# The down bias of a mixture of experts, moved from the expert loop to the end

**Profiler page.** How to read it: one execution, slowest core, us unless ns; L and a number is a source line. 1 busy time by engine, 2 the same in 40 slices (tenths; PEclk the granted TensorE clock), 3 DMA queues, 4 the chain that set the end, 5 groups by cost and what they waited for, 6 DMA issues and landing times. The chain is left out here.

```text
span 1910.4 us, 28484 instructions
## 1 busy us (share of the span) xinstructions
PE 1731.0 (91%) x10507; PEld 1301.9 (68%) x10507; DVE 1462.1 (77%) x1348; ACT 1040.9 (54%) x943; POOL 308.2 (16%) x220
## 2 busy tenths in 40 slices
PE   5999999857978739999999999999999999999991
PEld 2446666426953437888888888888888888888871
DVE  3643444467654538999999999999999999999983
ACT  3112222333312417777777777777777777777760
POOL 0000000005001010322222222222222222222110
PEclk7999999668988859999999999999999999999996
DMA  9584111210023188999999999999999999999944
GB/s 355 239 293 147 39 51 73 91 29 15 13 104 105 67 305 318 367 382 378 387 381 377 387 380 374 387 383 378 380 389 376 385 384 372 390 382 375 389 158 157
DMA packets 114345, 522.48 MB, mean 273 GB/s; under 512 B 14236, under 2 KB 16582, under 8 KB 79176
## 3 DMA queue, kind: packets, MB, share of 16 engines
q1 hardware_dynamic: 101580, 483.53, 64.4%
q0 software_dynamic: 9360, 34.08, 7.1%
q10 hardware_dynamic: 3340, 3.95, 0.6%
HBM read 490.92 MB, written 30.57 MB: 273 GB/s over the span
## 5 line engine op out<-in xcount | busy, mean ns | idle before, releaser
L2097 DVE TENSOR_TENSOR ex_weights_lo<-weight_ring,ex_weights_hi 128x2048 fp32r<-128x2048 f32 x256 | 574.0, 2284 | 4.1 <-ACT ex_weights_hi L2035 0.8
L2035 ACT CAST ex_weights_hi<-weight_ring 128x2048 fp32r<-128x2048 f32 x256 | 487.2, 1914 | 119.3 <-PE banks L2206 91.3
L2185 PE MATMUL banks<-ex_weights_hi,ex_rows_hi_lo 128*128 128x512 f32 x2048 | 517.1, 395 | 3.3 <-ACT ex_weights_hi L2035 3.3
L2185 PEld LDWEIGHTS banks<-ex_weights_hi,ex_rows_hi_lo 128*128 128x128 f32 x2048 | 382.0, 189 | 87.8 <-issue 6.8
L2102 DVE TENSOR_TENSOR ex_weights_lo<-weight_ring,ex_weights_hi 128x2048 fp32r<-128x2048 f32 x128 | 293.2, 2294 | 52.6 <-ACT ex_weights_hi L2042 52.5
L2042 ACT CAST ex_weights_hi<-weight_ring 128x2048 fp32r<-128x2048 f32 x128 | 244.7, 1914 | 101.1 <-PE banks L2185 101.1
L2185 PE MATMUL banks<-ex_weights_lo,ex_rows_hi_lo 128*128 128x512 f32 x1024 | 274.8, 390 | 0.0
L2206 PE MATMUL banks<-ex_weights_hi,ex_rows_hi_lo 128*128 128x512 f32 x1024 | 259.2, 396 | 2.1 <-ACT ex_weights_hi L2042 2.1
L2206 PEld LDWEIGHTS banks<-ex_weights_hi,ex_rows_hi_lo 128*128 128x128 f32 x1024 | 191.3, 189 | 54.4 <-issue 13.2
L2185 PEld LDWEIGHTS banks<-ex_weights_lo,ex_rows_hi_lo 128*128 128x128 f32 x1024 | 192.5, 188 | 41.2
L2206 PE MATMUL banks<-ex_weights_lo,ex_rows_hi_lo 128*128 128x512 f32 x512 | 137.7, 391 | 0.0
(11 more groups left out here) (371 smaller groups left out, 1838.9 us busy)
## 6 DMA issues: line engine op xcount, KB each, us to landing
weight_ring<-in_moe_w_gu SPq DMA_DIRECT2D x256, 1024.0 KB, 10.9
weight_ring<-in_moe_w_down SPq DMA_DIRECT2D x128, 1024.0 KB, 10.8
weight_ring<-in_w_ada SPq DMA_DIRECT2D x8, 2048.0 KB, 7.6
weight_ring<-in_w_in SPq DMA_DIRECT2D x6, 2048.0 KB, 16.9
weight_ring<-in_w_ada SPq DMA_DIRECT2D x8, 1024.0 KB, 20.5
weight_ring<-in_cache_k SPq DMA_DIRECT2D x24, 256.0 KB, 3.1
weight_ring<-in_cache_v SPq DMA_DIRECT2D x24, 256.0 KB, 4.0
arena<-in_x_prompt SPq DMA_DIRECT2D x8, 512.0 KB, 17.8
```

The lines of the kernel that those rows point to most:

```text
L2035: nc.scalar.copy(hi_of(i), raw_chunk(m, i)).then_inc(q["gu_hi"], 1)
L2097: V.tensor_sub(lo_of(i), raw_chunk(m, i), plain(hi_of(i))).then_inc(q["gu_lo"], 1)
L2185: last = T.matmul(m.bank[n], x[:, i, :], w[:, n * 512:(n + 1) * 512], start=False, stop=(i == GU - 1 and w is lo))
```

**Old kernel.**

- device time, median of 3 runs: 1918.68 us (1912.62 to 1919.42)
- the profiled execution's own time: 1912.36 us
- its span in the trace: 1910.4 us
- TensorE (PE) busy: 1731.0 us, 91% of the span
- VectorE (DVE) busy: 1462.1 us, 77%
- ScalarE (ACT) busy: 1040.9 us, 54%
- GpSimd (POOL) busy: 308.2 us, 16%
- granted TensorE clock, mean: 0.937 of full speed
- DMA: 522.48 MB, 273 GB/s over the span

**Reference program.**

```python
def moe_ffn(h, router_w, router_b, w_gu, b_gu, w_down, b_down):
    ...
    logits = xt @ router_w + router_b
    top_val, top_idx = lax.top_k(logits, TOP_K)          # TOP_K = 4
    top_w = jax.nn.softmax(top_val, axis=-1)
    ...
    def expert_block(args):                              # one block of up to 128 tokens of expert e
        e, toks = args
        gu = x_pad[toks] @ w_gu[e] + b_gu[e]
        gate = jnp.minimum(gu[:, :D_EXPERT], SWIGLU_LIMIT)
        up = jnp.clip(gu[:, D_EXPERT:], -SWIGLU_LIMIT, SWIGLU_LIMIT)
        act = (up + 1.0) * gate * jax.nn.sigmoid(gate * SWIGLU_ALPHA)
        return act @ w_down[e] + b_down[e]
    outs = lax.map(expert_block, (blk_e, slot_tok.reshape(n_blocks, blk)))
    y = jnp.zeros((n_tok + 1, D), jnp.float32).at[slot_tok].add(outs.reshape(-1, D) * slot_w[:, None])
    return y[:n_tok].reshape(B, T, D)

x = x + gt2 * moe_ffn(h2, router_w, router_b, moe_w_gu, moe_b_gu, moe_w_down, moe_b_down)
```

**Change tried.** The down bias leaves the expert loop. Routing makes a table of weights by token and expert (VectorE), transposes it (TensorE) and keeps it in SBUF. At the end of the loop it is multiplied by the 32 rows of `moe_b_down`, in two products for each of five token tiles; the result is gated and added to x2. The code of `combine` moves into `experts`, its buffers into the weight ring, which is free by then, and the barrier between the two goes. Of the biases only gate and up are split in routing. GpSimd no longer clears `y` and adds zeros at the start, and tells ScalarE itself when `y` is free. For the first expert the weight casts come before those of the rows.

```diff
 # mix_and_route
-        b_raw = w.take(3 * D, rows=EXPERTS)
+        b_raw = w.take(2 * D, rows=EXPERTS)
...
+            act.wait_ge(q["by_expert_psum"], 1)
+            nc.scalar.copy(m.token_weights, m.psum[0:EXPERTS, 512:512 + TOK])
...
+            link(V.tensor_mul(prod, hot, along(m.weights[:, :], EXPERTS)))
+            V.tensor_reduce(by_expert, prod.rearrange("p (t c) e -> p t e c", c=TOPK), AXX, ALU.add).then_inc(q["by_expert"], 1)
             dve.wait_ge(q["idx_mm"], 1)
...
             last.then_inc(q["idx_mm"], 1)
+            pe.wait_ge(q["by_expert"], 1)
+            for t in range(NT + 1):
+                r = rows_of(t)
+                last = T.transpose(m.psum[0:EXPERTS, 512 + t * P:512 + t * P + r], by_expert[0:r, t, :], m.ident[0:r, 0:r])
+            last.then_inc(q["by_expert_psum"], 1)
 # experts, SyncE
-            def load_dn(b, e, bias_only=False):
-                sp.wait_ge(q["down_bias_free"], b + 1)
-                sp.dma_start(down_bias, bias_rows(e)[:, 2 * D:3 * D]).then_inc(q["down_bias_in"], 16)
-                if bias_only:
-                    return
+            def load_dn(b, e):
                 for i in range(DN):
                     sp.wait_ge(q["dn_lo"], DN * b + i + 1)
                     load_chunk(sp, io, m, e, GU + i)
...
+            def last(b):
+                sp.wait_ge(q["gu_lo"], GU * (b + 2))
+
+            all_blocks(sp, first, body, last)
+            sp.dma_start(b_down, io["moe_b_down"][0]).then_inc(q["b_down_in"], 16)
+            sp.dma_start(row_p, m.mod_dram[NB:NB + 1, 5 * D:6 * D].broadcast_to([P, D])).then_inc(q["row_in"], 16)
+            sp.dma_start(row_s, m.mod_dram[0:NB, 5 * D:6 * D]).then_inc(q["row_in"], 16)
+            for t in range(NT + 1):
+                r = rows_of(t)
+                sp.dma_start(x2[0:r, t, :], m.x2_dram[t * P:t * P + r, :]).then_inc(x2_in[t], 16)
+            sp.wait_ge(q["sums_done"], 1)
+            for t in range(NT + 1):
+                r = rows_of(t)
+                sp.dma_start(total[0:r, t, :], m.sum_dram[t * P:t * P + r, :]).then_inc(total_in[t], 16)
...
 # experts, GpSimd
-            nc.gpsimd.memset(y, 0.0).then_inc(q["ones_set"], 1)
...
-                pool.wait_ge(q["y_out"], 16 * (b + 1))
+                if b is not first:
+                    pool.wait_ge(q["y_out"], 16 * b)
+                pool.sem_inc(q["y_free"], 1)
...
-            add(nc.gpsimd.tensor_copy(sum_idx, m.sum_idx[:, 0:1]), 1)
...
+            pool.sem_inc(q["sums_done"], 1)
 # experts, ScalarE and VectorE
             def rows_out(b):
-                act.wait_ge(q["y_out"], 16 * (b + 1))
+                act.wait_ge(q["y_free"], b + 1)
...
             def first(b, further):
+                gu_split(b, 0, 1, 2, 3)
                 xt_split(b)
-                gu_split(b, 0, 1, 2, 3)
...
+            for t in range(NT + 1):
+                r = rows_of(t)
+                part = (gate, up)[t % 2][0:r, :]
+                dve.wait_ge(q["token_bias_mm"], t + 1)
+                if t >= 2:
+                    dve.wait_ge(q["x2_biased"], t - 1)
+                at = (0, 2, 6, 4, 0)[t] * 512
+                V.tensor_mul(part, m.psum[0:r, at:at + D], gate_row(t)).then_inc(q["biased"], 1)
+                dve.wait_ge(x2_in[t], 16)
+                dve.wait_ge(q["biased"], t + 1)
+                V.tensor_add(x2[0:r, t, :], x2[0:r, t, :], part).then_inc(q["x2_biased"], 1)
+            for t in range(NT + 1):
+                r = rows_of(t)
+                dve.wait_ge(total_in[t], 16)
+                V.tensor_mul(total[0:r, t, :], total[0:r, t, :], gate_row(t)).then_inc(q["gated"], 1)
+                dve.wait_ge(q["gated"], t + 1)
+                dve.wait_ge(q["x2_biased"], t + 1)
+                V.tensor_add(total[0:r, t, :], total[0:r, t, :], x2[0:r, t, :]).then_inc(q["summed"], 1)
 # experts, TensorE
             def down(b):
-                pe.wait_ge(q["down_bias_in"], 16 * (b + 1))
                 pe.wait_ge(q["y_copied"], b + 1)
-                for n in range(2):
-                    last = T.matmul(m.bank[4 + n], ones3[0:GUP, :], down_bias[:, n * 512:(n + 1) * 512], start=True, stop=False)
-                last.then_inc(q["down_bias_free"], 1)
...
-                                                start=False, stop=(i == DN - 1 and k == 1 and w is lo))
+                                                start=(i == 0 and k == 0 and x is act_lo), stop=(i == DN - 1 and k == 1 and w is lo))
...
+            pe.wait_ge(q["b_down_in"], 16)
             for t in range(NT + 1):
...
+                if t == NT:
+                    pe.wait_ge(q["biased"], 1)
+                for n in range(2):
+                    done = T.matmul(bias_bank(t, n)[0:rows_of(t), :], m.token_weights[:, cols_of(t)],
+                                    b_down[:, n * 512:(n + 1) * 512], start=True, stop=True)
+                done.then_inc(q["token_bias_mm"], 1)
```

More of the change, by code:

```diff
@@ L1529, in mix_and_route @@
         w = Arena(m.wring)
-        b_raw = w.take(3 * D, rows=EXPERTS)
-        b_rest = w.take(3 * D, rows=EXPERTS)
-        b_part = [w.take(3 * D // 2, rows=EXPERTS).bitcast(BF16) for _ in range(GUP)]
+        b_raw = w.take(2 * D, rows=EXPERTS)
+        b_rest = w.take(2 * D, rows=EXPERTS)
+        b_part = [w.take(D, rows=EXPERTS).bitcast(BF16) for _ in range(GUP)]
         a = Arena(m.arena)
@@ L1550, in mix_and_route @@
         prod = a.take((NT + 1) * TOPK, EXPERTS)
+        by_expert = a.take(NT + 1, EXPERTS)
         over = a.take(6, EXPERTS)
@@ L1569, in mix_and_route @@
                  "h2t_psum h2t_copied logit_mm logit_read top_done exp_done chosen_done rank_mm rank_read count_mm slots_done "
-                 "own x2_out blk_ready lane_ready idx_mm idx_done b_hi b_mid b_r1 b_r2 b_lo b_out ones_set").split()
+                 "own x2_out by_expert by_expert_psum blk_ready lane_ready idx_mm idx_done b_hi b_mid b_r1 b_r2 b_lo b_out ones_set").split()
         q = dict({n: sem(n) for n in names if n != "h2_out"}, h2_out=[sem(f"h2_out{i}") for i in range(2)])
@@ L1595, in _ @@
                 sp.dma_start(row_s[:, i, :], m.mod_dram[0:NB, part * D:(part + 1) * D]).then_inc(q["rows_in"], 16)
-            sp.dma_start(b_raw[:, 0:2 * D], io["moe_b_gu"][0]).then_inc(q["bias_in"], 16)
-            sp.dma_start(b_raw[:, 2 * D:], io["moe_b_down"][0]).then_inc(q["bias_in"], 16)
+            sp.dma_start(b_raw, io["moe_b_gu"][0]).then_inc(q["bias_in"], 16)
             for t in range(NT + 1):
@@ L1631, in _ @@
             act.dma_start(tri, io["rank_tri"]).then_inc(q["consts_in"], 16)
-            act.wait_ge(q["bias_in"], 32)
+            act.wait_ge(q["bias_in"], 16)
             nc.scalar.copy(b_part[0], b_raw).then_inc(q["b_hi"], 1)
@@ L1895, in experts @@
         act_hi, act_lo = x_parts.take(2 * DN, P), x_parts.take(2 * DN, P)
-        a = sb("plain", 5 * D + D // 2)
+        a = sb("plain", 5 * D)
         xg = a.take(D)
@@ L1901, in experts @@
         y = a.take(D)
-        down_bias = a.take(D // 2, rows=GUP).bitcast(BF16)
+        w = Arena(m.wring)
+        x2 = w.take(NT + 1, D)
+        row_p = w.take(D)
+        row_s = w.take(D, rows=NB)
+        b_down = w.take(D, rows=EXPERTS)
+        total = w.take(NT + 1, D)
+        assert w.at <= GU * CH
         gu_bias = m.small.take(256).bitcast(BF16)
@@ L1908, in experts @@
         turn = m.small.take(1)
-        names = ("gu_bias_in gu_bias_free down_bias_in down_bias_free ones_set idx_copied xt_psum xt_hi_done xt_lo_done "
+        names = ("gu_bias_in gu_bias_free ones_set sums_done b_down_in row_in token_bias_mm biased x2_biased gated summed out idx_copied xt_psum xt_hi_done xt_lo_done "
                  "gu_hi gu_lo gu_used dn_hi dn_lo dn_used gu_free gate_done sig_done prod_done act_done "
-                 "actt_psum actt_hi_done actt_lo_done y_copied sum_idx_copied weight_copied").split()
+                 "actt_psum actt_hi_done actt_lo_done y_copied y_free sum_idx_copied weight_copied").split()
         q = dict({n: sem(n) for n in names}, xg_in=m.xg_in, y_out=m.y_out)
+        total_in = [sem(f"total_in{t}") for t in range(NT + 1)]
+        x2_in = [sem(f"x2_in{t}") for t in range(NT + 1)]
         hi_of = lambda i: w_hi[:, i % RING, :]
@@ L1918, in experts, with bias_bank @@
         block = ctx.enter_context(nc.Block())
+        def bias_bank(t, n):
+            return m.bank[(0, 2, 6, 4, 0)[t] + n]
         def all_blocks(engine, first, body, last):
@@ L1943, in expert_of @@
                 return b
-            def bias_rows(e):
-                return m.bias_dram[bass.ds(e, 1), :, :].rearrange("e i n -> (e i) n")
             def load_gu(b, e, bias_only=False):
@@ L1970, in first @@
                 load_gu(b, e, bias_only=not further)
-                load_dn(b, e, bias_only=not further)
+                if further:
+                    load_dn(b, e)
             def body(b, prev, ahead, further):
@@ L1977, in body @@
                     load_dn(b, expert_of(b, further))
```

(45 more changed lines are left out.)

**Estimate beforehand.** TensorE was taken to set the expert loop's pace, with VectorE and the DMA engines close behind; 17 us (loop), 3 (start) and 7 (end), less at most 1 for routing, made 27 us: 1918.7 to 1892 us, between 1880 and 1906.

**After the run.** Faster: a run takes 1.6% less time than it did.

The changed kernel takes 1886.44 us (median of 4 runs, 1880.21 to 1888.57). The kernel before, on the same chip, takes 1916.71 us (4 runs, 1912.62 to 1919.42). The ratio is 0.984, with a 95% interval of 0.981 to 0.987: 30 us, or 1.6%, faster. The profiled execution took 1888.3 us, with a span of 1886.5 us.

A forecast was written before the change was run, and what follows sets the result against it.

The forecast's parts named there:

- The loop: Expert loop: without the two bias products and their waits, 0.55 us less for each of 31 experts, 17 us.
- a wait that would remain: Between transposes and down products in the expert loop: about 0.15 us of the 0.70 us was left for it.
- The DMA engines: Expert loop: rate must rise from 373 to 379 GB/s, below 390; if already full, the loop keeps its period.
- The start: Start of the expert stage: clearing and zero scatter leave, weight casts no longer wait for the gather; 3 us less.
- The end: After the loop: the barrier and the rival x2 loads go, 7 us less.
- the late products fit into the wait for the sums: At the end: loads, ten bias products and ten VectorE operations (about 12 us) fit between last scatter and first gated product.
- The gap that I counted on: At the end, before the change: last scatter issued at 1873.15, first gated product at 1892.34.
- half-clock products that hold the final additions: At the end: late bias products at half clock delay the final additions; with full DMA engines, about 1925 us; slower 0.03.
- a slower kernel: Whole kernel: DMA engines already full and late bias products at half clock, about 1925 us; chance of slower 0.03.

**Why the prediction came out right, and which of its terms did not.**

The change makes the kernel 1.6% faster (1886.44 us against 1916.71), and I had forecast 1892 us, within 1880 to 1906. The main cause is as forecast: TensorE sets the pace of the expert loop, and the two bias products of each expert took 0.73 us of its row. With those products and their load taken out of the kernel before, and nothing else changed, the kernel ran 23.5 us faster (1887.13 us against 1910.6); with two products of zeros put back into the changed kernel, it was at 1907.85 us, the time of before within the measurement.

**The loop: right in kind, 5 us too small.** I priced the products and the gaps around them at 0.70 us, left 0.15 us for a wait that would remain, and came to 17 us for 31 experts. The trace of the changed kernel shows no wait left: the weight load of the first down product begins as the transposes' last one ends (1186.89 against 1186.91). The expert went from 35.77 to 35.04 us, and the loop became 22.3 us shorter.

Of the 0.73 us, about 0.45 us are the columns of the products and 0.28 us the time lost around them. In the loop, twelve products of 512 columns take 2.72 us, 0.227 us each, as two rows of the changed kernel show that lie one chunk of weights apart:

```profile
1180.68 1.98 PE L2242 MATMUL banks<-ex_weights_hi,ex_rows_hi_lo 128*128 128x512 f32 x8
...
1183.40 1.98 PE L2242 MATMUL banks<-ex_weights_hi,ex_rows_hi_lo 128*128 128x512 f32 x8
```

The two bias products have 512 columns each. In the kernel with products of zeros they start 0.23 us apart, at the same pace, though they have only 3 contraction rows. The rest is lost where one kind of product follows the other: their two weight loads take 0.11 us and come after a gap of 0.17 us, and the next load comes 0.42 us after them, which is longer than one such product; the profile puts neither gap down to a wait. The Trainium skill, on the page "TensorE: Matmul & The Clock Gate", section "Step-by-step: what each phase is for", says that TensorE pulls a weight load ahead of products in flight where the row groups don't conflict or where the load goes to the background weight buffer. The traces show both a load that runs ahead and one that comes late behind a 3-row product; whether row groups or the change from fp32 to bf16 make the difference no run here shows.

**The DMA engines were no limit.** I saw them in use 97% of the time at 373 GB/s, and feared that they would keep the period. From 720 to 1800 us, inside the loop, the share was 0.99 before and 1.00 after, and yet the rate rose from 379 to 385 GB/s, and between 800 and 1800 us no engine's wait was put down to a weight load. That the change also lets the down loads start earlier did not matter: with the loads held back as before, the expert still took 35.03 to 35.04 us.

**The start: right, and a little larger.** I expected 3 us; from GpSimd's first work to the first weight product it was 18.73 us before and 14.07 after, 4.7 us less. The clearing and the scatter of zeros went, and ScalarE's casts of the first weights were done before the gathered rows came.

**The end: wrong, and the step that failed is that the late products fit into the wait for the sums.** I expected 7 us less; from the last down product to the end of the span it became 1.5 us more (39.28 to 40.77). The gap that I counted on, from the last scatter to the first gated product, was 19.2 us. The 7 us taken off it leave 12 us, just the length of VectorE's ten operations, and I gave the ten bias products that stand in front of them no price. This is the chain of waits in the changed kernel (start, length, what):

```profile
1845.82 1.12 ACT ex_plain L2098
1846.94 4.59 issue
1851.54 17.54 PE banks L2288 x20
```

TensorE waits until ScalarE has copied the last block. Then 4.59 us go by without a wait that the profile shows. The trace has records of instructions that the timeline leaves out, and these fill the time: a value is read (0.49 us), and from 1847.84 to 1851.48 stands the branch around the blocks for overfull experts, 3.64 us. In all six traces of this case that branch took 3.3 to 3.6 us on TensorE and at most 0.07 us on each of the other engines. In the kernel before it ran from 1867.77 to 1871.33, while the last down products ran (until 1871.12), and held nothing up; in the changed kernel it comes behind the wait for ScalarE's copy, and everything after it waits.

Then the products run for 17.5 us, until 1869.07. The window of that stretch (us, busy time and count of PE, PEld, DVE, ACT, POOL, granted clock, DMA share, GB/s):

```profile
1851.50:1871.50 20.00, 17.52 (x20) 5.50 (x20) 12.10 (x10) 0.00 (x0) 0.00 (x0) 0.50 0.37 121
```

The granted clock is 0.50, 1.2 GHz, after 5.81 us in which TensorE had no work. One product of 512 plain fp32 columns, two entries in the trace, took 1.75 us. The loop's fp32r products of 512 columns start 0.43 us apart where the granted clock is 0.50 too (1832.81 and 1833.24 in the same trace), so the time is that of four of them. The Trainium skill, "FP8 and Floating Point Precision", section "TensorE Precision Notes", gives four passes for true fp32, and the trace agrees. At the loop's pace at full clock the ten products would take about 9 us (an estimate: ten times four times 0.227 us).

VectorE works through five tiles behind these products, so that its first gated sum runs only at 1871.56, 24.0 us after the last scatter was issued, though the loads of the sums were issued at 1854.65. Without the late products and VectorE's pass behind them, the first gated sum ran 10.6 us after the last scatter, and the end took 27.39 us after the last down product (1849.21 to 1876.6): 13.4 us less than in the changed kernel, and 11.9 us less than before. That kernel took 1872.69 us, against 1910.6 us for the kernel before on the same chip and 1883.26 us for the changed kernel with its down loads held back. So what left at the end did save time, more than the 7 us that I gave it, and the late work took it back. The barrier is the larger part: the loads of the sums are issued 7.05 us after the last scatter in the changed kernel (1847.60 to 1854.65), and 13.37 us after it before (1873.15 to 1886.52). I had named half-clock products that hold the final additions, but only as part of the way to a slower kernel.

**The sum.** I forecast 17 + 3 + 7 = 27 us of gain. The trace gives 22.3 + 4.7 - 1.5 = 25.5 us, and the medians 30. That the total was close is in part luck: the loop's surplus of 5.3 us and the start's of 1.7 us made up for most of the 8.5 us that the end missed, and nothing ties these errors to each other.

What stays open: why TensorE's branch takes 3.6 us where that of the other engines takes 0.07 us at most, and how much of the end would come back if TensorE waited for ScalarE's copy behind the branch and not in front of it, or if the late products came before the last down products. I tried neither.

**What to carry to other kernels.**

In a loop where one engine is never idle, a small instruction of another kind is priced from the rows around it, from the end of what stands before to the start of what stands behind, not by its own length. Here two products with 3 rows each cost 0.73 us: as much as two products with 128 rows (0.45 us), and 0.28 us more around them. All of that came back. Work that is moved to the end "into a wait" must be given its own start, clock and passes before it is called free, and the wait must be measured as it will be when the change has shortened it: ten plain fp32 products on an engine that had been idle started 5.8 us after its last work, took 17.5 us and ate the barrier's gain.

**What the runs showed of the hardware that I had not expected.**

- A DMA share of 0.99 to 1.00 in the loop was no limit: the rate went from 379 to 385 GB/s when the loop became 2% faster, and no engine waited for a weight load.
- A branch at the end of the loop took 3.3 to 3.6 us on TensorE in all six traces, and at most 0.07 us on the other engines. In the kernel before it ran while earlier products still ran and held nothing up; in the changed kernel it stood behind a wait, and its 3.64 us were paid in full.
- The same idle time of TensorE in front of the last down products cost differently. It is 3.18 us in both kernels below; in the changed kernel the first eight products then took 3.75 us, and in the kernel with only the loop's products removed 2.09 us. The granted clock over the 6 us or so that follow was 0.52 in the first and 1.00 in the second; what makes the difference no run here shows. First the changed kernel, then the other:

```profile
1831.82 3.75 PE L2259 MATMUL banks<-ex_weights_hi,ex_rows_hi_lo 128*128 128x512 f32 x8 [3.18 <-ACT ex_weights_hi L2079]
```

```profile
1834.39 2.09 PE L2200 MATMUL banks<-ex_weights_hi,ex_rows_hi_lo 128*128 128x512 f32 x8 [3.18 <-ACT ex_weights_hi L2040]
```
